# Decoder layer on one core: first slice of the last stage fetched a stage earlier, and the convolution's states waited for at the program's end

**Profiler page.** One profiled execution on the slowest core, in us unless ns is written; L12 is line 12 of the kernel. 1 busy time (PEld: TensorE's weight loads), 2 busy tenths in 40 slices (PEclk: granted clock), 3 DMA queues, 4 the chain that ended last, 5 costly groups with the idle time before them and its releaser, 6 DMA issues. The chain is left out here.

```text
span 1836.3 us, 27723 instructions
## 1 busy us (share of the span) xinstructions
PE 1615.3 (88%) x10715; PEld 1418.7 (77%) x10719; DVE 973.8 (53%) x1601; ACT 594.8 (32%) x1003; POOL 774.6 (42%) x925
## 2 busy tenths in 40 slices
PE   5799988999688866999699469999999995989997
PEld 2568887899566645899577469999999995878886
DVE  1561017640455534554424678887777775454543
ACT  2432132321344432222224343444333432332321
POOL 1431022221000017774113479999999991111111
PEclk7899999999799988898699779999999997999999
DMA  8335532220411048331413012222222213755662
GB/s 329 133 101 182 171 97 72 84 85 15 137 62 38 21 154 229 81 109 41 169 58 121 28 46 71 79 87 77 74 74 71 88 66 119 242 197 195 213 217 100
DMA packets 129381, 208.11 MB, mean 113 GB/s; under 512 B 38196, under 2 KB 86372, under 8 KB 125922
## 3 DMA queue, kind: packets, MB, share of 16 engines
q1 hardware_dynamic: 126786, 197.42, 33.1%
q10 hardware_dynamic: 2464, 8.91, 1.3%
HBM read 163.26 MB, written 42.91 MB: 112 GB/s over the span
## 5 line engine op out<-in xcount | busy, mean ns | idle before, releaser
L2692 DVE SCALAR_TENSOR_TENSOR fu_tmp<-fu_zp,fu_cw,fu_tmp 128x1024 f32<-128x1024 f32 x88 | 150.7, 1712 | 77.1 <-ACT fu_tmp L2627 75.6
L2919 PE MATMUL fd_ps<-fd_whi,fd_yhi 128*128 128x512 f32 x396 | 124.2, 395 | 25.9 <-DVE fd_wlo L2973 21.2
L2437 PE MATMUL fu_ps<-fu_thi,fu_whi 128*128 128x272 f32 (+2 forms) x672 | 138.8, 288 | 0.9 <-POOL fu_wlo L2469 0.9
L2437 PE MATMUL fu_ps<-fu_thi,fu_wlo 128*128 128x272 f32 (+2 forms) x672 | 139.1, 288 | 0.0
L2437 PE MATMUL fu_ps<-fu_tlo,fu_whi 128*128 128x272 f32 (+2 forms) x672 | 138.9, 288 | 0.0
L2936 ACT ACTIVATE fd_whi<-fd_w 128x1024 fp32r<-128x1024 f32 x66 | 69.9, 1060 | 188.4 <-PE fd_ps L2919 149.8
L2469 POOL TENSOR_TENSOR fu_wlo<-fu_s,fu_whi 128x512 fp32r<-128x512 f32 x84 | 120.4, 1444 | 18.8 <-ACT fu_whi L2583 18.4
L2919 PE MATMUL fd_ps<-fd_wlo,fd_yhi 128*128 128x512 f32 x396 | 123.2, 393 | 0.0
L2583 ACT ACTIVATE fu_whi<-fu_s 128x512 fp32r<-128x512 f32 x84 | 50.8, 629 | 218.3 <-POOL fu_s L2487 83.0
L2437 PE MATMUL fu_ps<-h_hi,fu_whi 128*128 128x272 f32 (+1 forms) x504 | 105.1, 290 | 14.8 <-POOL fu_wlo L2469 14.8
L2469 POOL TENSOR_TENSOR fu_wlo<-w_up_raw,fu_whi 128x512 fp32r<-128x512 f32 x67 | 109.6, 1637 | 9.7 <-ACT fu_whi L2583 9.7
(11 more groups left out here) (360 smaller groups left out, 3887.3 us busy)
## 6 DMA issues: line engine op xcount, KB each, us to landing
fd_w<-in_w_down SPq DMA_DIRECT2D x66, 512.0 KB, 4.2
wa<-in_w_ada SPq DMA_DIRECT2D x24, 1024.0 KB, 5.8
w_up_raw<-in_w_up SPq DMA_DIRECT2D x88, 256.0 KB, 2.6
scr_y<-fu_tmp SPq DMA_DIRECT2D x22, 544.0 KB, 4.6
fd_y<-scr_y SPq DMA_DIRECT2D x44, 192.0 KB
fp_w<-in_w_fm SPq DMA_DIRECT2D x15, 512.0 KB, 3.6
scr_qkv<-fp_y SPq DMA_DIRECT2D x9, 512.0 KB, 2.9
dr_stg<-scr_qkv SPq DMA_DIRECT2D x8, 576.0 KB, 5.9
```

What stands on the lines that cost most here:

```text
L2437: last = pe.matmul(lane_of(q, o)[:, n, 0:size], w[:, o, kk], part(low, kk, slice(c, c + size)), start=(kk == 0 and m == 0), stop=(kk == HK ...
L2692: one = dve.scalar_tensor_tensor(yp, a, w, yp, ALU.mult, ALU.add)
L2919: last = pe.matmul(ps[OUT_BANK[p][n]][:, c:c + 512], y[:, k, n * P:(n + 1) * P], w[:, k, c:c + 512], start=(f == 0 and m == 0), stop=(f == ...
```

**Old kernel.**

- median of three runs: 1836.54 us (1835.55 to 1841.49)
- the profiled execution's own time: 1838.04 us
- its span in the profile: 1836.3 us
- TensorE matmul (PE) busy: 1615.3 us, 88% of the span
- VectorE / GpSimd / ScalarE busy: 53% / 42% / 32%
- granted TensorE clock, mean: 0.93 of full speed
- last `ffn_up` store issued (L2379): at 1542.1 us
- first matmul of `ffn_down` (L2919): at 1554.54 us

**Task.**

```python
h = (rmsnorm(x, P['g_pre_ffn'][l]) * (1.0 + scale2) + shift2).astype(x.dtype)
up = h @ P['w_up'][l]                                             # 1024 -> 2 * 2816
up, ffn_conv_new = causal_dwconv(up, ffn_conv_prev, P['ffn_conv_w'][l])
a, b = jnp.split(up.astype(f32), 2, axis=-1)
y = (jax.nn.gelu(a) * b).astype(x.dtype) @ P['w_down'][l]         # 2816 -> 1024
x = x + (gate2 * rmsnorm(y, P['g_post_ffn'][l])).astype(x.dtype)
```

**Patch.** The first slice of `ffn_down` (g = 0) no longer goes through the ring. Its weights and its 384 columns of `y` are loaded in `ffn_up`, into the two halves of the weight buffer `w_up_raw`, once the last split of the up weights is done; they get a semaphore of their own, `first_in`. The ring is loaded with slices 1 to 3. The two state outputs are issued ahead of the last slice's store, nobody waits for them at the end of `ffn_up`, and SyncE waits for them (`st_out`, now a semaphore of the whole program) at the end of `ffn_down`. SyncE also waits for all stores of `y` once it has issued the ring's first loads. `up.close()`, which gave up the buffers `h_hi`, `h_lo` and `w_up_raw` ahead of `ffn_down`, is gone.

```diff
@@ ffn_up, block.sync
+            sp.wait_ge(lo_set, split_at(KF - 1, A22))
+            sp.wait_ge(s_set, 4 * (KF - 1))
+            sp.dma_start(K.w_down_first, K.w_down_d[0]).then_inc(K.first_in, 16)
+            sp.wait_ge(K.y_kept[0], 16)
+            sp.dma_start(K.y_first[:, NSAMP:P], K.scr_y[0, :, SEQ:TOK]).then_inc(K.first_in, 16)
+            sp.dma_start(K.y_first[:, P:3 * P], K.scr_y[0, :, 0:2 * P]).then_inc(K.first_in, 16)
             store(KF - 2)
-            store(KF - 1)
             sp.wait_ge(copied_a, 2 * KF)
             sp.wait_ge(copied_b, 2 * KF)
-            sp.dma_start(K.p_fconv, pst[:]).then_inc(st_out, 16)
-            sp.dma_start(K.s_fconv, prev[:]).then_inc(st_out, 16)
-            sp.wait_ge(st_out, 32)
+            sp.dma_start(K.p_fconv, pst[:]).then_inc(K.st_out, 16)
+            sp.dma_start(K.s_fconv, prev[:]).then_inc(K.st_out, 16)
+            store(KF - 1)
@@ ffn_down
+        def source(g):
+            return (K.w_down_first, K.y_first) if g == 0 else (wd[:, g % RING], yr[:, g % RING])
+        def loads(g):
+            return g // RING + (1 if g % RING else 0)
@@ block.sync
-            for g in range(RING):
+            for g in range(1, RING):
                 load(g)
+            for k in range(2):
+                sp.wait_ge(K.y_kept[k], 16 * KF // 2)
...
+            sp.wait_ge(K.st_out, 32)
@@ block.gpsimd (the same in block.scalar with w_in, and both sources in block.vector)
-                pool.wait_ge(yr_in[k], 32 * (g // RING + 1))
+                y = source(g)[1]
+                if g == 0:
+                    pool.wait_ge(K.first_in, 48)
+                else:
+                    pool.wait_ge(yr_in[k], 32 * loads(g))
@@ build
             K.w_up_raw = sb(up, "w_up_raw", [P, 2, KD, P])
             K.w_up_in = [sem(f"w_up_in{k}") for k in range(4)]
+            K.w_down_first, K.y_first = flat(K.w_up_raw[:, 0]), flat(K.w_up_raw[:, 1])[:, 0:3 * P]
+            K.first_in, K.st_out = sem("first_in"), sem("fconv_out")
             output_projection(nc, ctx, K)
             mixer.close()
             ffn_up(nc, ctx, K)
-            up.close()
             ffn_down(nc, ctx, K)
```

More of the change, by code:

```diff
@@ L2296, in ffn_up @@
         (small_in, hi_set, lo_set, s_set, f_set, td, th_set, l4_set, mm0, mm, tap_set, e0_set, p1_set, c11_set, u2_set, u3_set, u4_set, c22_set,
-         c12_set, c21_set, chain_s, conv_a_set, conv_b_set, gelu_set, y_set, zero_set, halo_a, halo_b, copied_a, copied_b,
-         st_out) = (sem("fu_" + n) for n in (
+         c12_set, c21_set, chain_s, conv_a_set, conv_b_set, gelu_set, y_set, zero_set, halo_a, halo_b, copied_a, copied_b) = (sem("fu_" + n) for n in (
              "small_in hi_set lo_set s_set f_set td th_set l4_set mm0 mm tap_set e0_set p1_set c11_set u2_set u3_set u4_set c22_set "
-             "c12_set c21_set chain conv_a_set conv_b_set gelu_set y_set zero_set halo_a halo_b copied_a copied_b "
-             "st_out").split())
+             "c12_set c21_set chain conv_a_set conv_b_set gelu_set y_set zero_set halo_a halo_b copied_a copied_b").split())
         block = own.enter_context(nc.Block())
@@ L2876, in part @@
                 (p, f), k = divmod(g, KF), g % RING
-                pool.wait_ge(yr_in[k], 32 * (g // RING + 1))
+                y = source(g)[1]
[3 more added lines that the diff above has]
+                    pool.wait_ge(yr_in[k], 32 * loads(g))
                 after(pool, mm, g - RING + 1)
                 if p == 0:
-                    pool.tensor_copy(y_hi[:, k, 0:NSAMP], yr[:, k, NSAMP:P])
-                    pool.tensor_copy(y_hi[:, k, P:W], yr[:, k, P:W]).then_inc(y_hi_set, 1)
+                    pool.tensor_copy(y_hi[:, k, 0:NSAMP], y[:, NSAMP:P])
+                    pool.tensor_copy(y_hi[:, k, P:W], y[:, P:W]).then_inc(y_hi_set, 1)
                 else:
-                    pool.tensor_copy(y_hi[:, k], yr[:, k]).then_inc(y_hi_set, 1)
+                    pool.tensor_copy(y_hi[:, k], y).then_inc(y_hi_set, 1)
             def finish(p, n, rows):
@@ L2933, in part @@
                 k = g % RING
-                act.wait_ge(w_in[k], 16 * (g // RING + 1))
+                if g == 0:
+                    act.wait_ge(K.first_in, 48)
+                else:
+                    act.wait_ge(w_in[k], 16 * loads(g))
                 after(act, mm, g - RING + 1)
-                act.activation(w_hi[:, k], wd[:, k], ACT.Copy).then_inc(w_hi_set, 1)
+                act.activation(w_hi[:, k], source(g)[0], ACT.Copy).then_inc(w_hi_set, 1)
             def finish(p, n, rows):
@@ L2964, in part @@
                 (p, f), k = divmod(g, KF), g % RING
+                w, y = source(g)
                 dve.wait_ge(y_hi_set, g + 1)
@@ L2967, in part @@
                 if p == 0:
-                    dve.tensor_tensor(y_hi[:, k, NSAMP:P], yr[:, k, NSAMP:P], y_hi[:, k, 0:NSAMP], ALU.subtract)
-                    dve.tensor_tensor(y_lo[:, k, P:W], yr[:, k, P:W], y_hi[:, k, P:W], ALU.subtract)
+                    dve.tensor_tensor(y_hi[:, k, NSAMP:P], y[:, NSAMP:P], y_hi[:, k, 0:NSAMP], ALU.subtract)
+                    dve.tensor_tensor(y_lo[:, k, P:W], y[:, P:W], y_hi[:, k, P:W], ALU.subtract)
                 else:
-                    dve.tensor_tensor(y_lo[:, k], yr[:, k], y_hi[:, k], ALU.subtract)
+                    dve.tensor_tensor(y_lo[:, k], y, y_hi[:, k], ALU.subtract)
                 dve.wait_ge(w_hi_set, g + 1)
-                dve.tensor_tensor(w_lo[:, k], wd[:, k], w_hi[:, k], ALU.subtract).then_inc(lo_set, 1)
+                dve.tensor_tensor(w_lo[:, k], w, w_hi[:, k], ALU.subtract).then_inc(lo_set, 1)
             def finish(p, n, rows):
```

**Estimate beforehand.** TensorE was taken to bound both stages, with its pause between them to be shortened: 8.3 us gained less 0.6 given back, or 7.7 us, for 1828.8 us (range 1826.0 to 1832.5).

**After the run.** The kernel needs nearly the same time, 0.42% less.

The changed kernel takes 1830.47 us (median of 20 runs, 1827.24 to 1836.3) against 1839.43 us for the kernel before (median of 20 runs, 1833.09 to 1846.8, the first three of them those in the table of the kernel before). The ratio is 0.9958, with a 95% interval of 0.9947 to 0.9969. That is 7.7 us less (5.7 to 9.7). The two medians are 9.0 us apart and the two means 7.8. The forecast was 7.7 us less, at 1828.8 us, counted from the 1836.54 us of the first three runs.

The account below looks back on a forecast made before the run.

Parts of the forecast that it names:

- Stage bound by TensorE, gain to be read from its pause: Both feed-forward stages: TensorE bounds them, so what counts is its idle time between them, 21.24 us.
- 3.4 us from the state outputs: End of ffn_up: SyncE neither issues them behind the store nor waits 2.1 us for one; ffn_down opens 3.4 us earlier.
- 5.3 us of loading gone, 2.6 us of splitting left: Start of ffn_down: slice 0 is already in SBUF, saving 5.3 us of loading; only some 2.6 us of splitting stays.
- The two terms were simply added: Between the stages: opening 3.4 us earlier and dropping 5.3 us of loading together bring the first matmul 8.3 us earlier.
- A slow start of 5.5 us in both: TensorE's start in ffn_down: clock still 0.50, 0.42 us a matmul, for the same 5.5 us as before.
- 0.6 us given back at slice 4: Ring in ffn_down: slice 4 wanted at 1562.9, ready at 1563.8; costs 0.9 us at most, 0.6 in the sum.
- The way to no gain: Start of ffn_down: loads hit the last store, clock stays 0.50 three more slices, 10 us, 1839 us; within 0.3%: 0.17.

**Why the prediction was right, and which of its steps was not.**

**The main cause.** TensorE is idle between the two feed-forward stages for 12.68 us where it was 21.24 us, 8.56 us less. The part of this from VectorE's last product to the next matmul, called the pause here, was 13.75 us and is 5.19 us. The two halves of the change, each made alone, shortened the pause by 5.08 us (first slice fetched early) and 2.63 us (state outputs ahead of the last store, not waited for); together they give 8.56. Nothing else in the traces differs by that much: from the first matmul of the last stage to the last squaring it took 270.4 to 271.7 us in all eight kernels of this study. The times show the gain of the whole, 7.7 us (5.7 to 9.7), but not of the halves: 2.6 us less for the early fetch alone (0.4 more to 5.5 less) and 0.7 us less for the state outputs alone (2.4 more to 3.7 less). The split rests on one trace of each.

**Stage bound by TensorE, gain to be read from its pause.** Right. From the first matmul of the last stage to the last squaring it took 270.79 us before and 271.56 us after, so 7.79 of the 8.56 us, counted from VectorE's last product, reach the last squaring.

**3.4 us from the state outputs.** The kernel was forecast to reach the barrier earlier by the wait for `s_fconv` and by the issues. Beside the early fetch the term is 3.48 us: with the old order and the wait put back the pause was 8.67 us, and it is 5.19 us with the whole change. It splits into 2.18 us of waiting and 1.30 us of issuing; with the outputs issued behind the store but not waited for, the pause was 6.49 us. Postponing the wait is not what the whole change gains by, however. With the outputs issued ahead of the store and the wait for them kept at the end of the stage, the pause was 5.24 us: issued 10.2 us before the store, they hold nobody up. Beside the early fetch the order alone gives 3.43 us; the postponed wait alone, without the new order, gives 2.18 us. The transfer of `s_fconv`, 352 KB, took 2.9 us from issue to landing in the kernel before. For transfers that GpSimd issues, the section "Anatomy of one DMA" of the page "DMA: Bandwidth & Descriptors" of the Trainium skill puts the fixed cost at about 2 us and says that most of it is the target memory's confirmation of the last byte. This one was issued by SyncE, and no run here splits its 2.9 us.

**5.3 us of loading gone, 2.6 us of splitting left.** The start behind the barrier was forecast at 2.6 to 2.7 us ahead of the first matmul; it took 1549.92 - 1547.38 = 2.54 us. The early fetch alone gave 5.08 us. Its three transfers, 672 KB, went at 1523.89 to 1525.2 us, when the transfer engines had nothing else to do (their busy share is 0.00 from 1519 to 1524 us in the kernel before, the same part of the stage). No wait of TensorE is seen there, but the fetch has a small price: from the first matmul of `ffn_up` to VectorE's last product it took 502.67 to 502.73 us in the five kernels with the fetch and 502.38 to 502.41 us in the three without it. What makes these 0.3 us was not tried. The forecast had them at nothing.

**The two terms were simply added.** Nearly right. The state outputs alone gave 2.63 us and not 3.4: slice 0 took 6.11 us to come in where it had taken 5.27. Against what one would think, the last store's transfer is not the main reason: with 32 KB of it left instead of 544 KB it was 5.89 us. SyncE is held for 1.3 to 2.2 us in one of its first issues behind the barrier, and now it was the issue of the first weights; that this makes the rest is argued from the rows and was not tried. With slice 0 fetched early the long issue falls on a later slice, which has time in the whole change.

**A slow start of 5.5 us in both.** This step was wrong, to the kernel's favour at first. The granted clock is at 0.50, the lower of its two levels (1.2 GHz), when TensorE starts in either kernel, and slice 0 begins with 0.43 us a matmul (two start 0.85 us apart). Before, slice 0 took 1560.98 - 1554.54 = 6.44 us, and the clock rose some 5.7 us in; after, 1555.36 - 1549.92 = 5.44 us, and it rose after 3.6 us. The windows of one us of either kernel in which it rose (engines' busy us, then granted clock; before first):

```profile
1560.00:1561.00 1.00, 1.00 (x6) 0.76 (x5) 0.93 (x2) 0.29 (x1) 0.00 (x0) 0.86 0.84 282
```

```profile
1553.00:1554.00 1.00, 1.00 (x5) 0.75 (x4) 0.28 (x1) 0.68 (x1) 0.38 (x2) 0.74 0.95 320
```

The shorter idle time doesn't explain it. Where TensorE had been idle for 12.7, 14.0 and 16.2 us, the slow start took 3.6, 5.9 and 3.9 us in other kernels of this study. The section "What's actually happening" of the page "TensorE: Matmul & The Clock Gate" of the Trainium skill says that the number of slow matmuls at a kernel's start differs between runs of one kernel. Here there is one trace of each kernel, so no run shows that; between the eight kernels it was 8 to 13 matmuls.

**0.6 us given back at slice 4.** The forecast was 0.9 us at most, since slice 4's loads are issued behind the stage's constants and TensorE needs it earlier. The wait is 0.68 us, ended by slice 4's low part. Where the loads of slices 4 to 7 were issued ahead of the constants it was gone. It costs more than the 0.68 us: two matmuls start 0.45 us apart elsewhere, here 1.29 us apart, and the two behind them 0.57.

```profile
1565.79 0.61 PE L2936 MATMUL fd_ps<-fd_wlo,fd_yhi 128*128 128x512 f32 x2
1567.08 0.73 PE L2936 MATMUL fd_ps<-fd_whi,fd_yhi 128*128 128x512 f32 x2 [0.68 <-DVE fd_wlo L2994]
1567.65 0.63 PE L2936 MATMUL fd_ps<-fd_wlo,fd_yhi 128*128 128x512 f32 x2
```

That is 0.96 us, and with the loads ahead of the constants the first pass was in fact 1.03 us shorter (83.09 against 84.12 us). The wait also hangs on the step before: with the outputs issued behind the last store, where the slow start took 5.9 us, the same ring gave TensorE no wait at all. So in the first pass the short slow start was won and lost again. The forecast came near with a slow start taken too long (5.5 us) and slices taken too short (3.4 to 3.5 us, where 16 matmuls at the full clock take 3.63).

**A loss that was not foreseen.** At the start of the second pass TensorE is idle for 4.68 us in either kernel and soon runs at the lower clock, and here the changed kernel is slower by 0.80 us, by the pieces of the two chains (before first):

```profile
1554.54 84.15 PE fd_ps L2919 x358
...
1645.23 180.08 PE fd_ps L2919 x786
```

```profile
1640.58 180.88 PE fd_ps L2936 x786
```

After the restart the clock was at 0.65, 0.50 and 0.99 in three windows of 2 us before, and at 0.50, 0.50 and 0.58 after:

```profile
1645.00:1647.00 2.00, 1.77 (x5) 1.45 (x6) 2.00 (x4) 0.06 (x1) 0.48 (x2) 0.65 0.00 0
1647.00:1649.00 2.00, 2.00 (x6) 1.52 (x6) 2.00 (x2) 0.00 (x0) 0.00 (x0) 0.50 0.05 13
1649.00:1651.00 2.00, 2.00 (x10) 1.65 (x9) 2.00 (x3) 0.00 (x0) 1.03 (x1) 0.99 0.89 301
```

```profile
1640.00:1642.00 2.00, 1.42 (x3) 1.17 (x4) 2.00 (x3) 0.41 (x1) 0.83 (x2) 0.50 0.00 0
1642.00:1644.00 2.00, 2.00 (x6) 1.60 (x5) 2.00 (x3) 0.00 (x0) 0.00 (x0) 0.50 0.03 8
1644.00:1646.00 2.00, 2.00 (x6) 1.57 (x6) 2.00 (x3) 0.00 (x0) 0.00 (x0) 0.58 0.82 242
```

So the sum in the traces is 8.56 us, 0.03 us of the first pass, in which the wait for slice 4 used up the 1.00 us won in slice 0, less 0.80 us: 7.79 us. The clock's two terms, 1.00 gained and 0.80 lost, nearly cancel, and a forecast from the pause and the ring alone was near for that reason too. They don't look independent. In the four kernels whose slow start took 3.6 to 3.9 us the second and third pass took 180.88 to 181.34 us, and in the four where it took 5.0 to 6.0 us they took 180.07 or 180.08 us, one with the early fetch among them. The loss thus goes with the short slow start and not with the change as such. What ties the two was not tried. The forecast named neither, so that they nearly cancel was luck.

**The way to no gain.** The forecast's rival was that the loads of slices 1 to 4 collide with the last store, TensorE works in short bursts and stays at the low clock. It didn't come: in the changed kernel slices 1 to 3 were ready in time, and the one wait for a slice was 0.68 us.

**What to carry to other kernels.**

A stage that ends with small outputs should issue them ahead of its last large store, as soon as they are ready. Then a wait for them ahead of the barrier costs nothing (here 5.24 against 5.19 us from the last product to the next matmul), and no wait has to be moved. What the next stage needs first and doesn't depend on this one's last result can be loaded into a buffer that has just come free; it took 5.08 us out of a pause in which TensorE had nothing to do, and cost 0.3 us in the stage that it was moved to. A ring whose first slices come earlier is then asked for its fifth earlier as well, so constants that are wanted later should stand behind its loads. Here that took 1.03 us off the first pass in the trace; one run of it, at 1832.28 us, doesn't show it in the time.

**What was unexpected in the hardware.**

One of SyncE's first issues behind the stage's barrier held it for long in every kernel: 1.39 us before, 1.64 after, and 1.29 to 2.17 in five of the others, where the issues beside it take 0.33 to 0.46. Except where it was spread over two issues (0.91 and 0.74 us), it ended 2.5 to 3.1 us behind the stage's first issue, at a load of weights or of `y`, and with 32 KB as with 544 KB of a store in flight. Whether it cost anything seems to hang on which load it hits: it fell on slice 1 in the kernel before, and on slice 0's weights where the state outputs alone were moved. Its cause is open.

The length of TensorE's slow start did not follow its idle time before it: 3.6 us after 12.7 us of idling (three kernels), 5.9 after 14.0, 3.9 after 16.2, 5.0 and 6.0 after 18.6 and 5.7 after 21.2. Slice 0 took 5.44 us with a short slow start and up to 6.54 us with a long one, so a forecast of this kind should allow about a microsecond for it wherever the engine starts at the lower clock.
